# A third pair of split buffers for weight tiles, paid from the descriptor reserve

## The diff under test

A pair takes 8 KB a partition, 4 KB for the high part and 4 KB for the low. `LEAD` is one less than the number of pairs, so the splits' places in the order of ScalarE and VectorE move ahead too. `stage_half` had three pairs already.

```diff
@@ stage_first
         g = Gather(K, c1, list(range(TB)), x, 0.0, 2.6, (6, 7), 8, 4, 3)
-        W, plan, un = Weights(K, c1, 0, 2, half.tile_us), Plan(), half.mix
+        W, plan, un = Weights(K, c1, 0, 3, half.tile_us), Plan(), half.mix
@@ kernel
-    nc = _bacc.Bacc("TRN2", target_bir_lowering=False, num_devices=1)
+    nc = _bacc.Bacc("TRN2", target_bir_lowering=False, num_devices=1, dynamic_dma_scratch_size=4096)
```

## The computation

```python
def peer_mixer(h, w_q, keys_1, keys_2, u_tab, v_tab):
    q = (hf @ w_q).reshape(t, PEER_HEADS, PEER_QUERY_DIM)
    ...
    experts = (e1 * PEER_N_KEYS + e2).reshape(t, PEER_HEADS * PEER_TOPK)     # (512, 128)
    gates = jax.nn.softmax(sc, axis=-1).reshape(t, PEER_HEADS * PEER_TOPK)
    ...
        a = jax.nn.gelu(jnp.einsum('td,ted->te', hb, u_tab[eb]).astype(jnp.float32), approximate=False)
        w = (gb * a).astype(hb.dtype)
        return jnp.einsum('te,ted->td', w, v_tab[eb])

# first block:   y = mix @ w_out;  x = x + gate1 * y;  h2 = modulate(x, ...);  x = x + gate2 * peer_mixer(h2, ...)
# second block:  proj = rms_norm(h) @ w_in;  two attentions;  h = h + mix @ w_out
#                h = h + (silu(u2 @ w_gate) * (u2 @ w_up)) @ w_down
```

## The kernel as it stood

| what | before |
|---|---|
| median of three executions | 2392.97 us |
| the profiled execution, its span | 2389.9 us |
| first and last gather issued, start | 394.1 and 1914.4 us |
| PE busy | 2140.0 us (90%) |
| DVE busy | 1506.0 us (63%) |
| ACT busy | 993.5 us (42%) |
| POOL busy | 918.4 us (38%) |
| bytes moved by DMA | 726.74 MB, mean 304 GB/s |
| of these the gather's queue | 540.59 MB |

### Profiler output for the unedited kernel

How to read it: one execution, slowest core, us unless ns; L and a number is a source line. 1 busy time by engine, 2 the same in 40 slices (tenths; PEclk the granted TensorE clock), 3 DMA queues, 4 the chain that set the end, 5 groups by cost and what they waited for, 6 DMA issues and landing times. The chain is left out here.

```text
span 2389.9 us, 24800 instructions
## 1 busy us (share of the span) xinstructions
PE 2140.0 (90%) x8551; PEld 1392.6 (58%) x8551; DVE 1506.0 (63%) x2989; ACT 993.5 (42%) x2304; POOL 918.4 (38%) x680
## 2 busy tenths in 40 slices
PE   7999888998998777786999889899999988888999
PEld 4787676555554323332665444565666667757887
DVE  5758456698895677755678876666776764442111
ACT  3215534434333222222544578445343345445443
POOL 3532003343334433343333534333343315205887
PEclk9998899999999999999999999999999999999999
DMA  7720045999999999999999999999999953103454
GB/s 271 265 109 1 1 187 224 381 408 404 408 403 387 416 420 421 420 418 421 373 391 374 419 401 344 397 394 386 420 420 419 419 211 141 53 1 107 179 191 159
DMA packets 111080, 726.74 MB, mean 304 GB/s; under 512 B 12519, under 2 KB 13546, under 8 KB 29802
## 3 DMA queue, kind: packets, MB, share of 16 engines
q0 software_dynamic: 74800, 540.59, 55.6%
q1 hardware_dynamic: 35520, 184.43, 20.3%
q10 hardware_dynamic: 634, 0.14, 0.0%
HBM read 716.45 MB, written 8.66 MB: 303 GB/s over the span
## 5 line engine op out<-in xcount | busy, mean ns | idle before, releaser
L1386 PE MATMUL ps<-uv_ring_a,expert_diag_a 128*128 128x512 f32 x1920 | 891.5, 609 | 141.1 <-ACT expert_diag_a L1362 122.6
L1151 POOL DMA_INDIRECT uv_ring_a<-in_peer_uv_dram,expert_idx x512 | 583.9, 1140 | 945.2 <-PE ps L1386 908.8
L1303 DVE CUSTOM_DVE_ANT_0 uv_ring_a<-uv_ring_a,x_rows 128x1024 f32<-128x1024 f32 x512 | 620.7, 1220 | 169.2 <-DMA uv_ring_a<-in_peer_uv_dram,expert_idx 168.2
L1386 PEld LDWEIGHTS ps<-uv_ring_a,expert_diag_a 128*128 128x128 f32 x1920 | 359.3, 193 | 580.9 <-issue 352.6
L1347 ACT ACTIVATE expert_gelu_a<-expert_dot_a 128x2 f32<-128x2 f32 x256 | 52.2, 204 | 783.3 <-DVE expert_dot_a L1303 783.1
L1476 POOL TENSOR_TENSOR w_low_b<-w_raw,w_high_b 128x1024 fp32r<-128x1024 f32 x96 | 229.2, 2392 | 236.2 <-ACT w_high_b L1468 185.6
L1476 DVE TENSOR_TENSOR w_low_a<-w_raw,w_high_a 128x1024 fp32r<-128x1024 f32 x142 | 173.5, 1223 | 187.3 <-ACT w_high_a L1468 186.8
L1468 ACT CAST w_high_a<-w_raw 128x1024 fp32r<-128x1024 f32 x146 | 151.0, 1038 | 90.9 <-PE ps L1489 71.5
L1362 ACT ACTIVATE expert_diag_a<-ident,expert_weight_a 128x128 f32<-128x128 f32 x480 | 168.7, 395 | 0.6 <-ACT expert_weight_a L1353 0.6
L1468 ACT CAST w_high_b<-w_raw 128x1024 fp32r<-128x1024 f32 x98 | 102.8, 1053 | 108.3 <-PE ps L1489 77.4
L1353 ACT ACTIVATE expert_weight_a<-expert_gelu_a,expert_gate 128x1 f32<-128x1 f32 x512 | 122.8, 286 | 8.9
(11 more groups left out here) (469 smaller groups left out, 3478.7 us busy)
## 6 DMA issues: line engine op xcount, KB each, us to landing
w_raw<-in_w_gu_dram SPq DMA_DIRECT2D x44, 1024.0 KB, 7.1
w_raw<-in_w_in_dram SPq DMA_DIRECT2D x24, 1024.0 KB, 5.3
w_raw<-in_w_down_dram SPq DMA_DIRECT2D x22, 1024.0 KB, 6.8
w_raw<-in_w_out_dram SPq DMA_DIRECT2D x16, 1024.0 KB, 7.6
w_raw<-in_w_peer_q_dram SPq DMA_DIRECT2D x16, 1024.0 KB, 9.1
in_raw<-in_w_in_dram SPq DMA_DIRECT2D x20, 512.0 KB, 6.6
uv_ring_a<-in_peer_uv_dram,expert_idx POOLq DMA_INDIRECT x512, 12.5
swab<-in_w_ada_dram SPq DMA_DIRECT2D x13, 512.0 KB, 6.8
```

Of the source, the lines that this page charges most:

```text
L1151: pool.indirect_dma_start(out=self.ring[:, n % self.RING, :], out_offset=None, in_=K.uv, in_offset=bass.IndirectOffsetOnAxis(ap=K.idx[self ...
L1303: dve.tensor_tensor_reduce(u, u, self.h[b][:, :], 1.0, 0.0, ALU.mult, ALU.add, self.a[:, s:s + 1]).then_inc(self.s_dot, 1)
L1386: ins = nc.tensor.matmul(self.bank(half), self.diag[q % self.DIAGS][:, :], self.ring[:, n % self.RING, D + 512 * half:D + 512 * half + 512 ...
```

## Timing with the edit

New time over old: 1.0024, so close to no change.

The kernel after takes 2400.04 us, the median of 20 executions (2392.36 to 2408.45); the kernel before, run beside it, takes 2392.97 us (20 executions, 2388.42 to 2403.41). The ratio is 1.0024 with a 95% interval of 1.0012 to 1.0035: the change makes the kernel slower by a quarter of a per cent, about 6 us (the two medians differ by 7.1 us). That lies within the band of 0.5%, on the slower side, and 1 us above the range.

A forecast was written before the change was run, and what follows sets the result against it. The prediction took the gather, bound by its DMA, as most of the affected time; 5 us ahead of the first gather plus 2 us inside it took 2393 to 2386 us, range 2370 to 2399 us.

The forecast's parts named there:

- The gather is bound by its DMA, and most of its shortfall cannot be returned: Gather: DMA runs 418 GB/s at full share, 380 and 363 beside the second block's products; losses some 50 us, mostly unrecoverable.
- The smaller reserve does not bind, for only about four gathers are in flight: Gather: starts every 2.98 us, 12.5 us landing, never more than 8 buffers; if it binds, 2470 us, given 4%.
- Two tiles ready at each start give back most of TensorE's 6.8 us ahead of the gather, 5 us in the sum: Chain ahead of the first gather: two tiles ready instead of one return most of PE's 6.8 us low-part wait; 5 us counted.
- ScalarE stands a little less in its waits, so diagonals come earlier, 2 us inside the gather: Inside the gather: more slack for splits, so PE's 121.4 us of diagonal waits eases a little; an estimated 2 us gained.
- Splits placed earlier may stand ahead of a diagonal or a dot product and cost some us: ACT and DVE orders: a milder way to a slower end, costing some us; slower by over 0.5% had 0.12.

## Review

### Why the prediction was wrong

The prediction was 2386 us, with a range of 2370 to 2399 us and 0.62 for a change within 0.5%. The measured 2400.04 us is on the other side of before, by a ratio of 1.0024 (1.0012 to 1.0035).

The main cause is one wait. The change puts the split of a weight tile, which makes its high part on ScalarE and its low part on VectorE, up to two tiles ahead of its product. For the third tile of the second projection (`tail_b`) this put the split ahead of the diagonals of gather slots 14 and 15 in ScalarE's fixed order, and ahead of slot 15's dot product in VectorE's, while the tile's load was still on its way: it was issued right behind three loads of 512 KB on the same queue and landed 20.5 us later, as late as before the change (20.4 us). ScalarE stood 8.66 us, VectorE 7.97 us, TensorE 7.61 us. The gather of slot 22, which needs slot 14's buffer, was issued 10.6 us later than before, and 4.4 us of that were still there at slot 48. The traced execution is 6.8 us longer than before from the start of the stage on, and 4.3 us of it lie in slots 0 to 48.

With all of the change left in, and only this load issued ahead of those others, the load landed in 9.8 us, the wait was gone, and the kernel took 0.9996 of before (0.9979 to 1.0012). With only two of the splits put back, to one tile ahead, it took 1.0001 (0.9987 to 1.0014), and with all 24 of this projection 0.9997 (0.9984 to 1.001). With all twelve loads of the projection somewhat earlier, but this one still behind those three, the wait stayed at 8.0 us and the kernel took 1.0018 (1.0003 to 1.0033). With the splits of this projection put still further ahead it took 1.0078 (1.0058 to 1.0099). The intervals are wide for so small a loss: that of the kernel after, 1.0012 to 1.0035, touches that of the one load and overlaps that of the two splits. That all these runs fall the same way, and that the traces show the wait come and go, carries the conclusion.

Point by point:

- *The gather is bound by its DMA, and most of its shortfall cannot be returned.* Right. The three stretches read 418, 380 and 363 GB/s before and 419, 379 and 366 after.
- *The smaller reserve does not bind, for only about four gathers are in flight.* It does not bind: with the reserve and the third pair and all splits at their old places the ratio is 0.999 (0.998 to 1.000). Landings keep their median of 12.5 us in the kernel after, and have 12.8 us in that run, traced in its slowest execution. That it does not bind because four are few enough was not tested.
- *Two tiles ready at each start give back most of TensorE's 6.8 us ahead of the gather, 5 us in the sum.* This term failed. It rests on a row that runs to 460 us, while the first gather is issued at 394 us: of the 6.8 us only 1.7 lie ahead of that issue. After the change it is 0.5 of 4.9 us, so the wait ahead of the first gather shrank by 1.2 us. The first gather nevertheless came 3.1 us later behind the start of the stage (85.0 us in place of 81.9), with the same 378 TensorE instructions busy 3.1 us longer at a granted clock of 0.89 in place of 0.96, and the first dot product came after 98.6 us in place of 98.5. Why the clock was lower is open. Tiles split earlier were tiles waited for earlier: ScalarE's standing for products fell from 27.4 to 15.1 us, that for landings rose from 14.7 to 27.3 us.
- *ScalarE stands a little less in its waits, so diagonals come earlier, 2 us inside the gather.* This is the step that decided the sign. The reasoning looked at one wait of the split, that for a free buffer, and found it to keep its place or gain slack. It did not look at the split's other wait, that for the landing of its tile, which loses all the slack that the lead takes: in `tail_b` the split went from 11 to 5 planned us behind the place of its load. Over the splits of the whole stage the idle time before them was 90.9 us before and 93.1 us after. TensorE's wait for diagonals grew from 121.4 to 127.2 us, with a longest piece of 7.6 us in place of 3.3.
- *Splits placed earlier may stand ahead of a diagonal or a dot product and cost some us.* This was named as a mild risk, and it is what came, on both engines, though not through the splits' own 1.04 us each: with two of `tail_b`'s 24 splits put back the loss no longer shows. What a moved split costs is what it waits for.

Two more things stay open. Slots 384 to 432 take 167.4 to 170.4 us in the six traces in which the second block's splits stand two tiles ahead, and 164.8 and 163.8 us in the two where they stand one ahead. That is 2.7 of the 6.8 us between the traces of before and after; no run isolated it, and the whole times of these kernels do not show it clearly. And whether the third pair at the old places gains anything is not settled, since its interval ends at 1.000.

### What to carry to other kernels

A deeper ring of buffers can be used in two ways: to let its writer run late, or to put its writer earlier in the order. In an order fixed ahead the second moves every wait of that instruction earlier, so check each of them, the landing of its input first, and move the load with it. A load's place is not its issue: what stands ahead of it on its queue, and how much that moves, decides when it lands. And an idle time that keeps its sum while its releaser changes, as 90.9 to 93.1 us here, is a sign that one wait was traded for another.

### What the runs showed of the hardware

- Four loads issued on one queue within 1.4 us, under a gather that keeps the DMA at a full share, landed 9.4, 12.8, 16.1 and 20.5 us after issue. The same 1 MB load issued ahead of the three, 0.7 us behind one more weight load, landed in 9.8 us, at a moment when the gather asked less of the DMA (31% of the engines' time in place of 81%); how much of the gain is the order on the queue was not isolated.
- A quarter of the descriptor reserve (4 KB a partition in place of 16) left the 512 indirect loads as they were: median issue 938 ns, median landing 12.5 us in the kernel after.
- A stand of TensorE of 7.6 us, from 458 us on, shows in the DMA only some 30 us later, as 266 GB/s at a share of 0.78 between 490 and 500 us. With 8 buffers and a landing of 12.5 us, the transfers already issued and the waiting weight loads hide it until then; that they do is argued. That the hole is there in the two traces with this wait, and not in the four whose ratio is about 1 nor in before, is shown.
